# Three orders of work around TensorE's gaps in a decoder layer: step blocks 5 to 7, the second keys, the third norm

## What was changed

The store of a chunk's left operands is split into its four parts. For the last chunk the first part (`hid_out`, products 1 and 2) is stored as soon as its source is there, the loads of step blocks 5 to 7 are issued, and then the other three parts are stored; blocks from 8 on are loaded as before, after all stores. The second part of keys (`keys_part(1)`) goes between the two halves of VG on TensorE, and the splits of U's second half and of the second block of keys move: the first ahead of the vg chain, the second into head 0 of attention. The product of the gating unit goes behind the part of keys in head 0. Ahead of the third norm's transposes TensorE makes 16 transposes of the identity, which nothing reads.

```diff
+            def lefts_parts(i, parts):
+                places_parts = ((slice(0, 2), hid_out[:, :, 0:HALF]), (slice(2, 5), hid_sums[:, 0:3, :]),
+                                (slice(5, 6), hid_out[:, 1:2, HALF:S]), (slice(6, 7), hid_sums[:, 3:4, :]))
+                for at, part in places_parts[parts]:
+                    sp.dma_start(steps_dram[:, at, i, 0, :], part).then_inc(ffn["stored"], 16)
+
             def lefts_store(i):
                 sp.wait_ge(ffn["hid_sums"], 4 * (i + 1))
-                for at, part in ((slice(0, 2), hid_out[:, :, 0:HALF]), (slice(2, 5), hid_sums[:, 0:3, :]),
-                                 (slice(5, 6), hid_out[:, 1:2, HALF:S]), (slice(6, 7), hid_sums[:, 3:4, :])):
-                    sp.dma_start(steps_dram[:, at, i, 0, :], part).then_inc(ffn["stored"], 16)
+                lefts_parts(i, slice(0, 4))
...
             for n, p in ((1, 1), (2, 2), (3, 6), (4, 5)):
                 sp.wait_ge(ffn["product"], NUMBER[UNITS - 1, p] + 1)
                 ring_load(n)
-            lefts_store(CHUNKS - 1)
+            sp.wait_ge(ffn["hid"], 4 * (CHUNKS - 1) + 3)
+            lefts_parts(CHUNKS - 1, slice(0, 1))
+            sp.wait_ge(ffn["product"], len(products))
+            sp.wait_ge(ffn["stored"], 64 * (CHUNKS - 1) + 16)
+            for n in (5, 6, 7):
+                ring_load(n)
+            sp.wait_ge(ffn["hid_sums"], 4 * CHUNKS)
+            lefts_parts(CHUNKS - 1, slice(1, 4))
             sp.wait_ge(ffn["stored"], 64 * CHUNKS)
-            sp.wait_ge(ffn["product"], len(products))
-            for n in range(5, N_V + 2):
+            for n in range(8, N_V + 2):
                 ring_load(n)
...
@@ ScalarE
             next_hi(N_VG + 1)
             next_hi(N_U)
+            keys_part(1)
+            next_hi(N_U + 1)
             act.wait_ge(ring_used, used(N_VG + 1))
             act.activation(vg_row[:, :], bank(0), ACT.Gelu_apprx_tanh).then_inc(mix["vg"], 1)
-            next_hi(N_U + 1)
-            keys_part(1)
-            next_hi(N_K[1])
...
-            later = {0: [N_MK[0]], 4: [N_MK[1]], 6: [N_MV[0], N_MV[0] + 1], 7: [N_WO, N_WO + 1]}
+            later = {0: [N_K[1], N_MK[0]], 4: [N_MK[1]], 6: [N_MV[0], N_MV[0] + 1], 7: [N_WO, N_WO + 1]}
...
@@ VectorE
             next_lo(N_U)
+            next_lo(N_U + 1)
...
-            next_lo(N_U + 1)
-            next_lo(N_K[1])
...
-            later = {0: [N_MK[0]], 4: [N_MK[1]], 6: [N_MV[0], N_MV[0] + 1], 7: [N_WO, N_WO + 1]}
+            later = {0: [N_K[1], N_MK[0]], 4: [N_MK[1]], 6: [N_MV[0], N_MV[0] + 1], 7: [N_WO, N_WO + 1]}
...
@@ TensorE
-            own_rows(0, N_VG, x_hi, x_lo, own)
+            split_ready(N_VG)
+            rows_part(pe, 0, x_hi, x_lo, 0, ring_hi(N_VG), ring_lo(N_VG), own).then_inc(ring_used, 1)
             keys_part(1)
+            split_ready(N_VG + 1)
+            rows_part(pe, 0, x_hi, x_lo, 1, ring_hi(N_VG + 1), ring_lo(N_VG + 1), own).then_inc(ring_used, 1)
             own_rows(1, N_U, x_hi, x_lo, own)
...
             for n in range(SBH):
                 scores(n)
+                if n + 2 < K_GROUPS:
+                    keys_part(n + 2)
+                else:
+                    mem_keys(2 * (n + 2 - K_GROUPS))
+                    mem_keys(2 * (n + 2 - K_GROUPS) + 1)
                 if n == 0:
...
                     mm.then_inc(mix["mixed"], 1)
-                if n + 2 < K_GROUPS:
-                    keys_part(n + 2)
-                else:
-                    mem_keys(2 * (n + 2 - K_GROUPS))
-                    mem_keys(2 * (n + 2 - K_GROUPS) + 1)
...
             for cb in range(2):
                 own_rows(cb, N_XO + 2 * cb, act_hi, act_lo, whole, xatt["o_full"])
+            for _ in range(16):
+                pe.transpose(bank(6)[:, 0:P], ident[:, :], ident[:, :])
             turn_half(own_norm, 2 * NORM3)
             turn_half(own_norm, 2 * NORM3 + 1)
```

## The computation

```python
h = h + 0.5 * rmsnorm(swiglu(rmsnorm(h, ffn1_pre_g), ffn1_w_gate, ffn1_w_up, ffn1_w_down), ffn1_post_g)
n = rmsnorm(h, mix_pre_g)
u, vg, q, k, vs = jnp.split(n @ w_in, splits, axis=-1)         # 512 columns each
u, vg = gelu(u), gelu(vg)
out_a = chunked_sgu(u, vg, sgu_norm_g, sgu_norm_b, sgu_w_s, sgu_b_s)   # u * (W_s LN(vg) + b), chunks of 128
out_b = stick_breaking_attention(heads(q), heads(k), heads(vs))        # 8 heads of 64
merged = concat([rmsnorm(out_a, sgu_out_g), rmsnorm(out_b, sb_out_g)])
h = h + rmsnorm(merged @ w_out, mix_post_g)
c = memory_cross_attention(rmsnorm(h, xa_pre_g), rmsnorm(mem, mem_norm_g), xa_w_q, xa_w_kv, xa_w_o)
h = h + rmsnorm(c, xa_post_g)
h = h + 0.5 * rmsnorm(swiglu(rmsnorm(h, ffn2_pre_g), ffn2_w_gate, ffn2_w_up, ffn2_w_down), ffn2_post_g)
return rmsnorm(h, final_norm_g)      # float32; d_model 1024, seq 1024, mem 256, d_ff 2816
```

## The kernel as it stood

| | |
|---|---|
| median of 3 runs | 1049.1 us (1030.99, 1049.1, 1105.79) |
| profiled execution | 1029.02 us |
| span of its cores | 1017.8 to 1027.3 us |
| mean granted clock of its cores | 0.985 to 0.992 |
| PE busy | 986.1 us, 96% of the span |
| DVE busy | 609.8 us, 59% |
| ACT busy | 475.9 us, 46% |
| POOL busy | 335.8 us, 33% |
| DMA | 198.71 MB, mean 193 GB/s |

### Its profile

One profiled execution on the slowest core, in us unless ns is written; L12 is line 12 of the kernel. 1 busy time (PEld: TensorE's weight loads), 2 busy tenths in 40 slices (PEclk: granted clock), 3 DMA queues, 4 the chain that ended last, 5 costly groups with the idle time before them and its releaser, 6 DMA issues.

```text
span 1027.3 us, 12112 instructions; the slowest of 8 cores (1017.8 to 1027.3 us)
## 1 busy us (share of the span) xinstructions
PE 986.1 (96%) x4666; PEld 820.8 (80%) x4666; DVE 609.8 (59%) x557; ACT 475.9 (46%) x615; POOL 335.8 (33%) x284
## 2 busy tenths in 40 slices
PE   3999999999999999999899999999999999989996
PEld 2987788888888888878788888888778898877885
DVE  5894555656645455552573516775364387569885
ACT  5742333333343333351564315644543476558773
POOL 3787687787735525503000000542001001002000
PEclk9999999999999999999999999999999999999998
DMA  8136686786633323354996627523552189999990
GB/s 274 55 117 220 246 288 232 256 277 230 225 113 113 122 73 112 136 182 141 320 334 220 204 82 246 183 84 95 180 186 82 44 285 263 262 300 278 301 340 37
DMA packets 110041, 198.71 MB, mean 193 GB/s; under 512 B 6432, under 2 KB 58144, under 8 KB 109984
## 3 DMA queue, kind: packets, MB, share of 16 engines
q1 hardware_dynamic: 108400, 192.70, 57.0%
q10 hardware_dynamic: 1584, 5.24, 2.1%
HBM read 157.03 MB, written 40.89 MB: 193 GB/s over the span
## 4 chain that ended last, share of the span: by engine, by line
PE 84%; DMA 5%; POOL 4%; DVE 3%; ACT 1%; issue 1%; SPq 1%; POOLq 0%; DVEq 0%; ACTq 0%
PE ps L1592 26%; PE ps L1594 26%; PE ps L1593 26%; POOL hid_sums L675 1%; DMA down_steps<-hid_sums 1%; PE ps L1848 1%; PE ps L1831 1%; DMA unit_raw<-in_ffn_w_gate 1%; POOL down_sums L687 1%; POOL block_sums L640 1%; DMA down_raw<-in_ffn_w_down 1%; PE ps L1842 1%; PE ps L1720 1%; DVE ring_def_r L1176 1%; DMA ring_def<-down_steps 1%
## 5 line engine op out<-in xcount | busy, mean ns | idle before, releaser
L1592 PE MATMUL ps<-rights,left_ring 128*128 128x512 f32 (+1 forms) x636 | 243.4, 383 | 4.9 <-ACT sum L884 2.5
L1593 PE MATMUL ps<-rights,left_ring 128*128 128x512 f32 (+1 forms) x636 | 242.9, 382 | 0.0
L1594 PE MATMUL ps<-rights,left_ring 128*128 128x512 f32 (+1 forms) x636 | 242.9, 382 | 0.0
L1592 PEld LDWEIGHTS ps<-rights,left_ring 128*128 128x128 f32 x636 | 120.1, 189 | 29.6 <-DVE left_ring L1233 4.2
L1594 PEld LDWEIGHTS ps<-rights,left_ring 128*128 128x128 f32 x636 | 120.1, 189 | 23.0
L1593 PEld LDWEIGHTS ps<-rights,left_ring 128*128 128x128 f32 x636 | 120.2, 189 | 22.6
L1233 DVE TENSOR_TENSOR left_ring<-block_sums,left_ring 128x512 fp32r<-128x512 f32 x84 | 86.2, 1033 | 51.3 <-ACT left_ring L837 51.3
L1233 DVE TENSOR_TENSOR left_ring<-unit_raw,left_ring 128x512 fp32r<-128x512 f32 x63 | 65.2, 1037 | 56.3 <-ACT left_ring L837 56.3
L837 ACT ACTIVATE left_ring<-unit_raw 128x512 fp32r<-128x512 f32 x63 | 39.0, 630 | 120.9 <-PE ps L1594 57.3
L640 POOL TENSOR_TENSOR block_sums<-unit_raw 128x512 f32<-128x512 f32 x42 | 62.8, 1495 | 54.8 <-DVE left_ring L1233 51.1
L837 ACT ACTIVATE left_ring<-block_sums 128x512 fp32r<-128x512 f32 x84 | 52.5, 626 | 38.3 <-PE ps L1594 34.2
(11 more groups left out here) (409 smaller groups left out, 2277.7 us busy)
## 6 DMA issues: line engine op xcount, KB each, us to landing
ring_def<-down_steps SPq DMA_DIRECT2D x25, 512.0 KB, 8.0
unit_raw<-in_ffn_w_gate SPq DMA_DIRECT2D x22, 512.0 KB, 6.9
unit_raw<-in_ffn_w_up SPq DMA_DIRECT2D x22, 512.0 KB, 6.7
down_raw<-in_ffn_w_down SPq DMA_DIRECT2D x11, 1024.0 KB, 5.8
down_steps<-down_sums SPq DMA_DIRECT2D x11, 1024.0 KB, 5.9
down_steps<-hid_sums SPq DMA_DIRECT2D x11, 768.0 KB, 4.9
ring_def<-in_w_in SPq DMA_DIRECT2D x14, 512.0 KB, 4.8
ring_gh<-down_steps SPq DMA_DIRECT2D x12, 512.0 KB, 12.9
```

The source lines that it names most:

```text
L1592: pe.matmul(dst, lh, rh, start=first, stop=False, skip_group_check=read_on_the_way)
L1593: pe.matmul(dst, lh, rl, start=False, stop=False, skip_group_check=read_on_the_way)
L1594: return pe.matmul(dst, ll, rh, start=False, stop=last, skip_group_check=read_on_the_way)
```

## Forecast, written ahead of the run

The prediction took TensorE as the bound, busy 986.1 of 1027.3 us. Gains of 4.5, 3.6 and 0.5 us sum to 8.6 us off the profiled 1029.0, about 1020.5 us, range 1015 to 1031.

## On the chip

Run time went down by 0.94%.

| | before | after |
|---|---|---|
| median, 8 runs each | 1039.26 us (1027.26 to 1118.9) | 1038.9 us (1018.72 to 1145.11) |
| after over before | | 0.9906, 95% interval 0.9885 to 0.9928 |

The kernel is about 9.7 us faster (0.0094 of 1029). In many executions of either kernel two or four cores ran at a lower granted clock, which lifts the medians alike and is left out of the ratio; in the profiled one of the changed kernel these were cores 4 and 5, so its trace is read on core 3, the core of the rows of before.

A forecast was written before the change was run, and what follows sets the result against it.

The forecast's parts named there:

- The wait at step block 5: At step block 5: loading blocks 5 to 7 earlier removes a 2.9 us wait and 1.6 us of clock loss, 4.5 us.
- The wait in VG: At the second half of VG: a part of keys covers the split, 2.1 us of wait plus lost clock, 3.6 us.
- The chain that makes the gated input later, and nothing to wait for it: Gating chain: it ends some 3 us later, its product moves behind a part of keys, so nothing new should wait.
- The 16 turns of the identity ahead of the third norm: Ahead of the last FFN: turns fill about half of a 3.4 us wait; 0.5 us counted, the clock may still fall.
- The way to a slower kernel: Two weight splits ahead of head 1's scan delay every head, sums' store queues behind 3 MB of loads; about 1034 us.

## Review

### Why the prediction was right, and where it was off

The main cause: TensorE no longer waits at two places for weights to be split (at the sixth of the 39 step blocks, block 5, and at the second half of VG), and no longer runs at half clock behind those waits, as four and six of the eight cores did. Loading step blocks 5 to 7 ahead of the last chunk's sums alone made the stretch from the first step block to the turn of q 272.8 us, where it was 274.2 to 279.2. Putting a part of keys between the halves of VG alone made the stretch from the turn of q to the first scores 17.2 us, where it was 19.9 to 21.5. The sum on the slowest core before, 4.8 + 4.3 us and 0.5 us behind the third norm, is 9.6 us; 8.6 us were forecast, and the measured ratio of 0.9906 is 9.7 us. That 9.6 and 9.7 lie so close is partly chance: the ratio compares whole executions, and the start of the first step block alone differs by 5 to 6 us from core to core.

- **The wait at step block 5, forecast at 4.5 us with its clock loss: right for the slowest core, too much for the others.** The loads of blocks 5 to 7 no longer stand behind the store of the last sums, and the wait is gone. It was worth 4.8 us on core 3 and 3.3 us in the mean of eight cores. The forecast read one core. On the core that began its step blocks at 456.0 us, TensorE waited 1.3 us for block 5 and the clock stayed at 1.00; on the one that began at 460.4 it waited 2.9 us, and the clock behind the wait was 0.66 in 5 us. Both had their sums ready 12.4 us after the first step block. From there to the start of the block's first split it took the first core 12.0 us (468.44 to 480.43) and the second 13.55 us (472.80 to 486.35): the store took 6.3 and 6.7 us, the load 5.7 and 6.8, and that is the difference of the waits. The four cores with spans of 1024.9 to 1027.3 us had the long wait, the four with 1017.8 to 1021.3 the short one, so what was won on the slow ones counts in full.
- **The wait in VG, forecast at 3.6 us: the mechanism was right, the size too small; 4.3 us on core 3, 3.8 in the mean.** A part of keys in the gap covers the split. The term took the 2.1 us that the profile calls a wait. Cores that had this wait without a fall of the clock lost 2.7 us to it (19.9 against 17.2). From the start of the last product before the gap to the first one after it are 2.53 us instead of 0.23, and the next two starts are 0.34 and 0.25 us apart, which makes 2.4. The other 0.3 us stand at the second half of U, whose first product starts 0.37 us behind the one before and the next one 0.34 us later, instead of 0.23 each. The clock added 1.6 us (forecast 1.5), on six of eight cores.
- **The chain that makes the gated input later, and nothing to wait for it: right.** The gated input was ready 19.2 us after the turn of q instead of 16.4, and from the first scores to the third norm the kernel took 161.0 to 161.1 us before and after. Two splits ahead of the second head's scan, instead of one, put off that scan by 0.7 us (762.52 on core 3, when its input was ready at 761.8), and the part of keys covers that.
- **The 16 turns of the identity ahead of the third norm, forecast at 0.5 us: about that on core 3, less in the mean, and the size rests on luck.** From the norm's first turn to the turn of the first hidden activations core 3 gained 0.5 us and the mean of eight cores 0.2 (13.0 before, 12.8 after). The turns held the clock on three cores of eight, core 3 among them, and did not on five (0.72 in 6 us). Where they held it, most of the gain went into a wait for the hidden activations (`own_hid`), which VectorE makes only after four splits of 2.2 us each, as the forecast had it. With the turns alone taken out of the changed kernel the way from the norm's first turn to the end of the program took 107.2 us in the mean of six cores instead of 106.5, but the kernel before took 106.6, so their worth in this change is 0.2 us in the mean. That the clock may still fall was said ahead, but the term was not made smaller for it.
- **The way to a slower kernel** that was named ahead was a late store of the sums and late scans in attention, for 1034 us. Neither cost anything: the first block behind that store, block 8, was ready 9 us before its turn, and the stretch with the scans kept its 161.0 to 161.1 us.

The clock itself: with PEclk at 1.00 products of 512 columns start 0.227 us apart (2.4 GHz), and behind a wait 0.43 us apart (1.2 GHz). The Trainium skill, "TensorE: Matmul & The Clock Gate", section "Wait — 56ns, not 53.3ns?", puts them at 426.7 ns at the low level, with which the trace agrees, and at 215.7 ns at the full one, where this kernel measures 5% more; here the measurement decides. With the old order kept and turns of the identity put into both gaps, PEclk was 1.00 behind both on all eight cores, where it had been 0.66 in 5 us on the slowest. That gave back 1.6 us at each gap where the clock had fallen, and not the wait itself. The Trainium skill, "TensorE: Matmul & The Clock Gate", section "What's actually happening", says that activity releases the throttle, and these traces agree.

### What to carry to other kernels

Where an in-order DMA queue holds loads behind a store that waits for the last sums, ask which part of the store the next loads really read; here 0.5 MB of it, ready some 13 us earlier, gave three blocks of cover. Close a wait with work that has to be done anyway where there is some: here it gave 4.3 us at the second half of VG, where filling the same gap with turns that nothing reads gave 1.6. Such filling has a price where it lasts longer than the wait: 24 turns made the stretch of the step blocks 1.1 us longer on the cores that waited 1.1 to 1.4 us there. Read a gap on all cores before pricing it, and look who makes the next input before paying for a held clock.

### What the runs showed of the hardware that was not expected

- The same wait of 2.14 us at the same place let the clock fall on some cores and not on others: 15 products in the 5 us behind it on core 3 of the kernel before, 22 on core 0 (us, PE busy, PEclk, DMA share, GB/s; core 3, then core 0). A longer wait can even leave the clock alone where a shorter one does not: in the kernel with the new key order and the old loads, core 3 waited 2.8 us for block 5 and kept 1.00, core 4 waited 2.5 us and fell (the last two lines). What decides is left open; the length of the wait alone does not.

```profile
743.92:748.92 5.00, 5.00 (x15) 0.66 0.50 180
```

```profile
736.37:741.37 5.00, 5.00 (x22) 1.00 0.58 204
```

```profile
489.37:494.37 5.00, 5.00 (x22) 1.00 0.98 302
```

```profile
490.66:495.66 5.00, 5.00 (x15) 0.66 1.00 308
```

- Turns of the identity that fill half of the gap ahead of the third norm (1.9 us of turns, 1.6 us of wait left) held the clock on three cores of eight. Turns that left at most 0.7 us of a wait held it on eight of eight, at two places. Without turns it fell ahead of or behind the third norm's turns on all eight cores of each of the five kernels that have none there.
